# Rows of the first two token sets: ten a head beside the routing in four buffers, the turn at unit 24, and a third weight buffer from the first query on

## The chip, the cores and the metric

The kernel runs on one core of one Trainium2 chip. The core has TensorE (matrix products), VectorE, ScalarE and GpSimd (elementwise work), SyncE (which issues DMAs here), and 16 DMA engines that serve all queues. The metric is the device time of one execution in microseconds, the median of several runs; lower is better.

## The reference, cut to what matters

One decoder layer on 512 tokens of width 2048: a mixing part (mLSTM and RWKV-7 branches), then a retrieval part, which is what the change touches. All arithmetic is float32.

```
q = (xt @ w_query).reshape(NT, PEER_HEADS, 2, D_KEY // 2)
s = einsum('nhpd,pkd->nhpk', q, sub_keys)
v1, i1 = top_k(s[:, :, 0], 16); v2, i2 = top_k(s[:, :, 1], 16)
cand = v1[..., :, None] + v2[..., None, :]
best, ci = top_k(cand, 16)                    # 8 heads x 16 = 128 experts a token
idx = e1 * 128 + e2;  gate = softmax(best)
act = gelu(einsum('cd,ced->ce', xc, expert_u[ic]))
out = einsum('ce,ced->cd', gc * act, expert_v[ic])
```

There are 16384 experts, each one row of 2048 in `expert_u` and one in `expert_v`.

## The kernel before

**Two ways to the same sum.** 320 of the 512 tokens are computed densely: TensorE multiplies them with all rows of `expert_u`, streamed as units of 1 MB (128 x 2048), and later with all rows of `expert_v`; the gates of the chosen experts are spread into a dense table by products of one-hot matrices. The other 192 tokens ("sets": 128 first, then 64, whose 128 experts lie side by side on the partitions as 64 columns) are done by gathering: an indirect DMA fetches one row per partition (1 MB, `fetch`, `L686`), and VectorE multiplies it with the tokens and sums (`use`, `L1448`). The first set has 128 such rows, the second 64, and 192 more follow for `expert_v` (`L1451`).

**A unit of weights.** SyncE loads it into `raw` (two buffers, by `load_unit`), ScalarE copies it rounded into `wh` (`split_hi`, `L393`), GpSimd writes the remainder `raw - wh` into `wl` (`split_lo`, `L412`), and TensorE makes 48 products of it (`L417` to `L419`). A load waits until the unit two before it has its `wl`. `wh` and `wl` have two buffers each. In the values' stage a third buffer, `raw2`, is there already (`load_value`, `value_hi`, `value_lo`).

**The stages around the change.** First the routing: 8 heads of 8 units each (two query units with 512 columns, six with scores of 320 columns), in which VectorE finds the best 16 twice over the keys (`top16`, 4 tiles each), then over the candidates, and then computes `idx`. VectorE works on head h while TensorE is on head h+1. Then eight closing units; then 48 units of the gates, counted here from 0: in units 0 to 31 TensorE makes two gate products beside a unit's scores, in 32 to 47 one; then units 48 to 71 with scores alone; then the values.

**The order of the rows** is a table made before the program is built. The first 8 rows of heads 0 to 6 are fetched beside the routing: `EARLY_AT` says behind which unit's `wl` GpSimd issues which row of the head before, `EARLY_NOW`, `EARLY_KEYS` and `EARLY_NEXT` where VectorE uses them (at the end of a head's work, behind the first or second search of the next head's keys, behind its `idx`). Ten more (`TAIL`) go beside the closing units. The rest of the first set, 62 rows, is spread evenly over units 0 to 25 of the gates, the second set's 64 over units 28 to 66 (`fetches`). A row fetched in unit j is used in unit j+1 (`USED`). `J_TURN` is the unit in front of which the second set's tokens are turned into place by 16 transposes (`turn`).

**Row buffers.** Row n goes to the buffer whose last row is the oldest (`ROW_AT`), and `fetch(n)` waits until that row is used (`row_used`). Until unit 69 there are five: four quarters of `H`, whose contents are parked in memory meanwhile, and `rowb1`. GpSimd does everything in order: behind a fetch that waits stands the next unit's `wl`.

Of the kernel before, what the change touches and what calls it, by code (L numbers as in the profile page):

```python
# [26 lines left out]
P = 128  # L27
# [50 lines left out]
J_TURN, W_GROUP = 28, 21  # L78
# [19 lines left out]
EARLY, TAIL = 8, 10  # L98
EARLY_ALL = EARLY * (HEADS - 1)
EARLY_AT = {2: (0, 1), 3: (2, 3), 4: (4,), 5: (5,), 6: (6,), 7: (7,)}  # L100
EARLY_NOW, EARLY_KEYS, EARLY_NEXT = range(0, 4), ((), ()), range(4, EARLY)
# [22 lines left out]
R_GATED = F_REST - 5  # L124
# [52 lines left out]
def build(nc, stream, lora_w, params, x_t, keys_t, u_rows, v_rows, out_t):  # L177
# [14 lines left out]
    with ctx:  # L192
# [113 lines left out]
        rows_low = [stage[1][:, NKEYS - D // GT:, :].rearrange("p e t -> p (e t)"), sb("rowb1", [P, D])[:, :]]  # L306
# [14 lines left out]
        raw_v = raw + [sb("raw2", [P, 2048])]  # L321
# [3 lines left out]
        def row_buffer(n):  # L325
            b = ROW_AT[n]
            return rows_low[b] if b == 1 else quarter_h(max(b - 1, 0)) if FETCHED_AT[n] < J_BACK else rows_low[0] if b == 0 else rows_high[b - ROWS_LOW][:, :]
# [69 lines left out]
        def load_value(sp, k):  # L397
            sp.wait_ge(w_lo, U_PEER + k - 1 if k < 2 else U_PEER if k == 2 else U_PEER + k - 2)
            sp.dma_start(raw_v[k % 3][:, :], stream[U_PEER + k]).then_inc(w_loaded[k % 3], 16)

        def value_hi(act, k):
            act.wait_ge(w_loaded[k % 3], 16 * (k // 3 + 1) + (8 * U_PEER if k % 3 < 2 else 0))
            act.wait_ge(w_used, U_PEER + k - 1)
            act.activation(wh[k % 2][:, :], raw_v[k % 3][:, :], ACT.Copy).then_inc(w_hi, 1)  # L404

        def value_lo(pool, k):
            pool.wait_ge(w_hi, U_PEER + k + 1)
            pool.tensor_tensor(wl[k % 2][:, :], raw_v[k % 3][:, :], wh[k % 2][:, :].bitcast(F32), ALU.subtract).then_inc(w_lo, 1)  # L408
# [104 lines left out]
        def _(sp):  # L513
# [75 lines left out]
            for n in range(U_PEER - 8, U_PEER):  # L589
                load_unit(sp, n, n % 2)  # L590

            def load_values(g, s, ahead=True, first=False):

                for c in range(NC4):
                    load_value(sp, NC4 * g + c)
# [18 lines left out]
        def _(pool):  # L614
# [74 lines left out]
            for h in range(HEADS):  # L689
                for c in range(PER_HEAD):  # L690
                    split_lo(pool, U_QUERY + PER_HEAD * h + c, c % 2)
                    for i in EARLY_AT.get(c, ()) if h else ():
                        if i == 0:
                            pool.wait_ge(sets_ready, h + 1)
                            pool.wait_ge(xg_ready, 1)
                        if EARLY * (h - 1) + i >= 0:
                            fetch(EARLY * (h - 1) + i)
            for m, n in enumerate(range(U_ROUTED, score_unit(SC_GATES))):
                split_lo(pool, n, n % 2)
# [12 lines left out]
            for j in range(F_ALL):  # L712
                split_lo(pool, score_unit(SC_GATES) + j, j % 2)
                for n in FETCHED[j]:
# [6 lines left out]
                    if j >= J_BACK:  # L721
                        pool.wait_ge(gates_stored[1], 16 + 8 * GB)
# [21 lines left out]
        def _(act):  # L744
# [312 lines left out]
            with act.Fori(1, HEADS) as h:  # L1057
                act_route(h)
# [87 lines left out]
            for c in range(NC4):  # L1146
# [9 lines left out]
                if c < 2:  # L1156
                    value_hi(act, NC4 * g + c + 2)
# [977 lines left out]
```

## Time and profile before

| what | us |
| --- | --- |
| median of 3 runs | 4069.86 (4068.22 to 4072.91) |
| the profiled execution | 4066.02 |
| its span, first to last instruction | 4063.9 |
| TensorE busy in the span | 3865.1 (95%) |
| VectorE busy | 2448.9 (60%) |
| GpSimd busy | 2352.7 (58%) |
| ScalarE busy | 1338.7 (33%) |
| moved by DMA | 958.97 MB, 236 GB/s on average |

Times in the rows are counted from the span's start. PE is TensorE, DVE is VectorE, ACT is ScalarE, POOL is GpSimd, SP is SyncE. A bracket at the end of a timeline row tells how long the engine idled before the instruction and whose end it waited for. PEclk is the granted clock of TensorE as a share of the full one. The mean clock of the whole span was 0.983.

### The profile page before, as it was taken

The numbers are of one execution on the slowest core, as the hardware profiler recorded it, in microseconds if no ns is written. First come the engines' busy times: TensorE is split into PE (matmuls) and PEld (weight loads), VectorE is DVE, ScalarE is ACT, GpSimd is POOL, SyncE is SP. The second block draws the span as 40 slices with busy tenths as digits, with TensorE's granted clock in tenths as the row PEclk, the third lists the DMA queues.
The fourth block names the chain that finished last, engine by engine and source line by source line (L and its number), as shares of the span: only waits on it lengthen the run. The fifth ranks groups of instructions, "written<-read, shape, count | busy, mean of one in ns | idle before, by whom it ended". The sixth has DMA issues, their size and how long they took to land.

```text
span 4063.9 us, 67270 instructions
## 1 busy us (share of the span) xinstructions
PE 3865.1 (95%) x27521; PEld 3420.8 (84%) x27521; DVE 2448.9 (60%) x3532; ACT 1338.7 (33%) x1380; POOL 2352.7 (58%) x994
## 2 busy tenths in 40 slices
PE   7999999999999999989999989999988999999997
PEld 5777777777778777869999989899988999999997
DVE  4343344433473555146878789986446777776776
ACT  4332233322332222123333334443233333333333
POOL 5332233322333344436666676667778999998995
PEclk8999999999999999989999999999999999999999
DMA  3222222222222344235676789999989999998994
GB/s 116 103 77 82 89 87 84 82 89 82 83 98 99 110 147 161 97 122 217 257 277 259 276 334 421 421 359 369 371 327 406 405 398 407 399 406 326 415 406 175
DMA packets 216723, 958.97 MB, mean 236 GB/s; under 512 B 18328, under 2 KB 92312, under 8 KB 114352
## 3 DMA queue, kind: packets, MB, share of 16 engines
q1 hardware_dynamic: 126832, 478.30, 32.1%
q0 software_dynamic: 55296, 402.68, 24.0%
q10 hardware_dynamic: 34368, 74.69, 4.7%
q8 instruction: 175, 2.87, 0.3%
q14 instruction: 52, 0.43, 0.0%
HBM read 891.01 MB, written 64.52 MB: 235 GB/s over the span
## 4 chain that ended last, share of the span: by engine, by line
PE 64%; POOL 11%; DMA 10%; DVE 7%; issue 3%; ACT 2%; SPq 1%; ACTq 0%; POOLq 0%; DVEq 0%
PE ps L417 17%; PE ps L419 16%; PE ps L418 16%; POOL wl L408 6%; DMA rowb<-v_rows,idx 4%; DMA raw<-stream 3%; POOL wl L412 3%; PE ps L1706 2%; PE ps L2029 2%; DVE ps L1451 2%; PE ps L2031 1%; PE ps L2030 1%; DVE H L1448 1%; DMA stage<-v_rows,idx 1%; POOL rowb L686 1%
## 5 line engine op out<-in xcount | busy, mean ns | idle before, releaser
L412 POOL TENSOR_TENSOR wl<-raw,wh 128x2048 fp32r<-128x2048 f32 x268 | 1242.7, 4637 | 1441.8 <-ACT wh L393 1440.6
L417 PE MATMUL ps<-xh,wh 128*128 128x320 f32 (+1 forms) x3904 | 1420.8, 364 | 87.3 <-POOL wl L412 62.3
L419 PE MATMUL ps<-xh,wl 128*128 128x320 f32 (+1 forms) x3904 | 1375.0, 352 | 0.0
L418 PE MATMUL ps<-xl,wh 128*128 128x320 f32 (+1 forms) x3904 | 1374.6, 352 | 0.0
L417 PEld LDWEIGHTS ps<-xh,wh 128*128 128x128 f32 x3904 | 742.1, 190 | 192.4 <-issue 66.8
L393 ACT ACTIVATE wh<-raw 128x2048 fp32r<-128x2048 f32 x270 | 517.1, 1915 | 939.6 <-PE ps L419 737.9
L419 PEld LDWEIGHTS ps<-xh,wl 128*128 128x128 f32 x3904 | 741.5, 190 | 83.0
L418 PEld LDWEIGHTS ps<-xl,wh 128*128 128x128 f32 x3904 | 742.9, 190 | 81.2 <-issue 7.7
L2029 PE MATMUL ps<-gah,wh 128*128 128x320 f32 x2048 | 645.7, 315 | 55.3 <-POOL wl L408 23.7
L2031 PE MATMUL ps<-gah,wl 128*128 128x320 f32 x2048 | 634.7, 310 | 0.0
L2030 PE MATMUL ps<-gal,wh 128*128 128x320 f32 x2048 | 634.6, 310 | 0.0
L408 POOL TENSOR_TENSOR wl<-raw,wh 128x2048 fp32r<-128x2048 f32 x128 | 590.7, 4615 | 65.9 <-ACT wh L404 62.8
L2029 PEld LDWEIGHTS ps<-gah,wh 128*128 128x128 f32 x2048 | 386.6, 189 | 79.0 <-POOL wl L408 34.0
L404 ACT ACTIVATE wh<-raw 128x2048 fp32r<-128x2048 f32 x126 | 241.5, 1917 | 557.3 <-PE ps L2031 467.0
L1451 DVE SCALAR_TENSOR_TENSOR ps<-rowb,coef,ps 128x2048 f32<-128x2048 f32 x151 | 355.2, 2352 | 104.9 <-DMA rowb<-v_rows,idx 103.5
L1448 DVE SCALAR_TENSOR_TENSOR H<-H,ps 128x2048 f32<-128x2048 f32 x153 | 346.8, 2283 | 106.9 <-DMA H<-u_rows,idx 106.4
L2030 PEld LDWEIGHTS ps<-gal,wh 128*128 128x128 f32 x2048 | 386.9, 189 | 0.0
L2031 PEld LDWEIGHTS ps<-gah,wl 128*128 128x128 f32 x2048 | 386.6, 189 | 0.0
L1535 DVE TENSOR_TENSOR H<-ps,H 128x320 f32<-128x320 f32 x512 | 236.8, 485 | 117.3 <-PE ps L2031 113.1
L686 POOL DMA_INDIRECT H<-u_rows,idx x153 | 146.1, 955 | 87.3 <-DVE H L1448 58.7
L686 POOL DMA_INDIRECT rowb<-v_rows,idx x151 | 145.5, 964 | 34.5 <-issue 26.4
L1082 ACT ACTIVATE stage<-ps 128x512 f32<-128x512 f32 x80 | 90.6, 1132 | 165.7 <-PE ps L1980 147.9
(334 smaller groups left out, 3986.6 us busy)
## 6 DMA issues: line engine op xcount, KB each, us to landing
raw<-stream SPq DMA_DIRECT2D x396, 1024.0 KB
gelu_scratch<-preb ACTq DMA_DIRECT2D x128, 160.0 KB
gates_scratch<-stage ACTq DMA_DIRECT2D x10, 2048.0 KB
gt<-gates_scratch SPq DMA_DIRECT2D x32, 640.0 KB
act<-gelu_scratch SPq DMA_DIRECT2D x32, 640.0 KB
mergegate_scratch<-sgb ACTq DMA_DIRECT2D x32, 256.0 KB, 2.0
sgm<-mergegate_scratch SPq DMA_DIRECT2D x32, 256.0 KB, 2.7
h_in<-x_t SPq DMA_DIRECT2D x4, 1024.0 KB, 7.8
```

Source lines behind the costliest of these rows:

```text
L393: act.activation(wh[s][:, :], raw[s][:, :], ACT.Copy).then_inc(w_hi, 1)
L408: pool.tensor_tensor(wl[k % 2][:, :], raw_v[k % 3][:, :], wh[k % 2][:, :].bitcast(F32), ALU.subtract).then_inc(w_lo, 1)
L412: pool.tensor_tensor(wl[s][:, :], raw[s][:, :], wh[s][:, :].bitcast(F32), ALU.subtract).then_inc(w_lo, 1)
L417: pe.matmul(dst, w_h, h[:, kx, lo:], start=start, stop=False)
L418: pe.matmul(dst, w_h, l[:, kx, lo:], start=False, stop=False)
L419: return pe.matmul(dst, w_l, h[:, kx, lo:], start=False, stop=stop)
L686: pool.indirect_dma_start(row_buffer(n), None, u_rows if n < ALL else v_rows, bass.IndirectOffsetOnAxis(ap=idx[:, slot(n):slot(n) + 1], ax ...
L1448: dve.scalar_tensor_tensor(b, b, 1.0, xg, ALU.mult, ALU.mult, accum_out=dots[:, slot(n):slot(n) + 1]).then_inc(row_used, 1)
L1451: dve.scalar_tensor_tensor(xg, b, coef[:, slot(n):slot(n) + 1], xg, ALU.mult, ALU.add).then_inc(row_used, 1)
L2029: pe.matmul(dst, w_h, gah[s][:, e, :], start=e == 0, stop=False)
L2030: pe.matmul(dst, w_h, gal[s][:, e, :], start=False, stop=False)
L2031: last = pe.matmul(dst, w_l, gah[s][:, e, :], start=False, stop=e == GE - 1)
```

## The change

- `EARLY` goes from 8 to 10: rows 0 to 9 of each of the first seven heads are fetched and used beside the routing, 70 in place of 56. Row 4 is now used between the two searches of the keys, rows 5 and 6 behind the second, rows 7 to 9 behind `idx`.
- All rows before unit 69 go through four buffers, the quarters of `H` (homes 0, 2, 3, 4). `rowb1` is used from unit 69 on.
- The third weight buffer `raw2` takes the place in memory where `rowb1` was, and all units from the first query on use three buffers in turn: `load_late`, `late_hi`, `late_lo`. A load waits until the unit three before it has its `wl`.
- `J_TURN` goes from 28 to 24: the remaining 48 rows of the first set are spread over units 0 to 21, the turn stands in front of unit 24, and the second set's 64 rows are spread over units 24 to 66.
- ScalarE's and SyncE's loops over heads and gates are written out, since the buffer in turn is a constant of each unit. From unit 69 on a fetch waits for both gate stores.

The rows of the gates' table at the places where four buffers meet the order (row: unit of its fetch; the row whose use it waits for: the unit of that use): 84: 1; 80: 1. 93: 5; 89: 5. 95: 6; 91: 6. 106: 11; 102: 11. 108: 12; 104: 12. 117: 16; 113: 16. 119: 17; 115: 17. In all other units, and everywhere in the table of before, the row waited for is used in an earlier unit.

```diff
@@ module level
-J_TURN, W_GROUP = 28, 21
+J_TURN, W_GROUP = 24, 21
-EARLY, TAIL = 8, 10
+EARLY, TAIL = 10, 10
-EARLY_AT = {2: (0, 1), 3: (2, 3), 4: (4,), 5: (5,), 6: (6,), 7: (7,)}
-EARLY_NOW, EARLY_KEYS, EARLY_NEXT = range(0, 4), ((), ()), range(4, EARLY)
+EARLY_AT = {1: (-1,), 2: (0, 1), 3: (2, 3), 4: (4, 5, 6), 5: (7,), 6: (8,)}
+EARLY_NOW, EARLY_KEYS, EARLY_NEXT = range(0, 4), ((4,), (5, 6)), range(7, EARLY)
-    homes = range(ROWS_LOW if J_BACK <= FETCHED_AT[n] < J_HIGH else ROWS)
+    homes = (0, 2, 3, 4) if FETCHED_AT[n] < J_BACK else (0, 1) if FETCHED_AT[n] < J_HIGH else range(ROWS)
@@ tiles
-        rows_low = [stage[1][:, NKEYS - D // GT:, :].rearrange("p e t -> p (e t)"), sb("rowb1", [P, D])[:, :]]
+        row_0 = stage[1][:, NKEYS - D // GT:, :].rearrange("p e t -> p (e t)")
+        raw_late = raw + [sb("raw2", [P, 2048])]
...
-        raw_v = raw + [sb("raw2", [P, 2048])]
+        row_1 = sb("rowb1", [P, D])
@@ weights, in place of load_value, value_hi and value_lo
+        def load_late(sp, n):
+            k = n - U_QUERY
+            sp.wait_ge(w_lo, n - 1 if k < 2 else U_QUERY if k == 2 else n - 2)
+            sp.dma_start(raw_late[k % 3][:, :], stream[n]).then_inc(w_loaded[k % 3], 16)
+
+        def late_hi(act, n):
+            k = n - U_QUERY
+            act.wait_ge(w_loaded[k % 3], 16 * (k // 3 + 1) + (8 * U_QUERY if k % 3 < 2 else 0))
+            act.wait_ge(w_used, n - 1)
+            act.activation(wh[n % 2][:, :], raw_late[k % 3][:, :], ACT.Copy).then_inc(w_hi, 1)
+
+        def late_lo(pool, n):
+            pool.wait_ge(w_hi, n + 1)
+            pool.tensor_tensor(wl[n % 2][:, :], raw_late[(n - U_QUERY) % 3][:, :], wh[n % 2][:, :].bitcast(F32), ALU.subtract).then_inc(w_lo, 1)
@@ SyncE
-            with sp.Fori(0, (U_PEER - U_QUERY) // 2 - 4) as h:
-                for c in range(2):
-                    load_unit(sp, U_QUERY + 2 * h + c, c)
+            for n in range(U_QUERY, U_PEER - LOADS_LAST):
+                load_late(sp, n)
@@ GpSimd
-                    split_lo(pool, U_QUERY + PER_HEAD * h + c, c % 2)
+                    late_lo(pool, U_QUERY + PER_HEAD * h + c)
...
                     if j >= J_BACK:
-                        pool.wait_ge(gates_stored[1], 16 + 8 * GB)
+                        for s in range(2):
+                            pool.wait_ge(gates_stored[s], 16 + 8 * GB)
@@ ScalarE
-                split_hi(act, n + 2, s if w is None else w)
+                late_hi(act, n + 2)
...
-            with act.Fori(1, HEADS) as h:
+            for h in range(1, HEADS):
                 act_route(h)
```

GpSimd in the third head of the routing, from its second unit's `wl` on, before (an `L412` is one unit's `wl`, an `L686` a fetch of rows):

```order
L412 TENSOR_TENSOR wl1<-raw1,wh1 128x2048
L412 TENSOR_TENSOR wl0<-raw0,wh0 128x2048
L686 DMA H<-u_rows,idx 128x2048 x2
L412 TENSOR_TENSOR wl1<-raw1,wh1 128x2048
L686 DMA H<-u_rows,idx 128x2048
L686 DMA rowb1<-u_rows,idx 128x2048
L412 TENSOR_TENSOR wl0<-raw0,wh0 128x2048
L686 DMA H<-u_rows,idx 128x2048
L412 TENSOR_TENSOR wl1<-raw1,wh1 128x2048
L686 DMA H<-u_rows,idx 128x2048
L412 TENSOR_TENSOR wl0<-raw0,wh0 128x2048
L686 DMA H<-u_rows,idx 128x2048
```

and now (the same are `L411` and `L688`):

```order
L411 TENSOR_TENSOR wl1<-raw2,wh1 128x2048
L688 DMA H<-u_rows,idx 128x2048
L411 TENSOR_TENSOR wl0<-raw0,wh0 128x2048
L688 DMA H<-u_rows,idx 128x2048 x2
L411 TENSOR_TENSOR wl1<-raw1,wh1 128x2048
L688 DMA H<-u_rows,idx 128x2048 x2
L411 TENSOR_TENSOR wl0<-raw2,wh0 128x2048
L688 DMA H<-u_rows,idx 128x2048 x3
L411 TENSOR_TENSOR wl1<-raw0,wh1 128x2048
L688 DMA H<-u_rows,idx 128x2048
L411 TENSOR_TENSOR wl0<-raw1,wh0 128x2048
L688 DMA H<-u_rows,idx 128x2048
```

One row of the head before stands behind the second unit, the fifth unit has three fetches in place of one ahead of the sixth unit's `wl`, the weights take `raw0`, `raw1` and `raw2` in turn, and every row goes to `H`.

VectorE between the first and the second search of the keys in the second head, before (`L1458` ends the weights of the head before, `L1431` begins the second search):

```order
L1456 TENSOR_REDUCE sm<-ex 128x4
L1457 RECIPROCAL sm<-sm 128x4
L1458 TENSOR_TENSOR EG<-ex,sm 128x4x16
L1431 MAX ps<-ssb 128x8
L1433 MAX_INDEX i<-ps,ssb 128x8
```

and now:

```order
L1459 TENSOR_REDUCE sm<-ex 128x4
L1460 RECIPROCAL sm<-sm 128x4
L1461 TENSOR_TENSOR EG<-ex,sm 128x4x16
L1451 SCALAR_TENSOR_TENSOR H,dots<-H,ps 128x2048
L1434 MAX ps<-ssb 128x8
L1436 MAX_INDEX i<-ps,ssb 128x8
```

One row (`L1451` in the changed text) stands between the two; two more stand behind the second search, ahead of the candidates.

GpSimd in units 4 to 6 of the gates, before:

```order
L412 TENSOR_TENSOR wl0<-raw0,wh0 128x2048
L686 DMA rowb1<-u_rows,idx 128x2048
L686 DMA H<-u_rows,idx 128x2048
L412 TENSOR_TENSOR wl1<-raw1,wh1 128x2048
L686 DMA H<-u_rows,idx 128x2048 x3
L412 TENSOR_TENSOR wl0<-raw0,wh0 128x2048
L686 DMA rowb1<-u_rows,idx 128x2048
L686 DMA H<-u_rows,idx 128x2048
```

and now:

```order
L411 TENSOR_TENSOR wl0<-raw1,wh0 128x2048
L688 DMA H<-u_rows,idx 128x2048 x2
L411 TENSOR_TENSOR wl1<-raw2,wh1 128x2048
L688 DMA H<-u_rows,idx 128x2048 x3
L411 TENSOR_TENSOR wl0<-raw0,wh0 128x2048
L688 DMA H<-u_rows,idx 128x2048 x2
```

Both have seven rows in three units here; what is other is the buffer each goes to, and with it the row whose use it waits for.

## Rows read from the trace of the kernel before

**Rows 1.** Windows by stage: stretch, us, busy us of engines (instructions), clock, DMA share, GB/s
```profile
1905.00:2322.00 417.00, 417.00 (x2524) 390.34 (x2523) 339.75 (x936) 139.86 (x132) 280.57 (x101) 1.00 0.72 269
2401.00:2639.00 238.00, 218.14 (x1535) 214.26 (x1533) 212.29 (x352) 110.09 (x98) 164.61 (x82) 0.98 1.01 417
2639.00:3014.00 375.00, 346.77 (x2337) 343.89 (x2338) 224.96 (x295) 130.12 (x116) 263.27 (x113) 0.96 0.93 364
3014.00:3097.00 83.00, 70.78 (x458) 69.69 (x457) 39.22 (x37) 28.45 (x35) 60.53 (x30) 0.94 0.91 357
```

**Rows 2.** Timeline of VectorE, heads: start, us, instruction, [idle before <- releaser]
```profile
2038.90 0.29 DVE L1431 MAX8 v<-ssb 128x8 f32<-128x128 f32 x1 [0.77 <-ACT ssb L1048]
2094.96 2.29 DVE L1448 SCALAR_TENSOR_TENSOR H<-H,ps 128x2048 f32<-128x2048 f32 x1
2097.17 2.28 DVE L1448 SCALAR_TENSOR_TENSOR H<-H,ps 128x2048 f32<-128x2048 f32 x1
2105.48 0.29 DVE L1431 MAX8 v<-ssb 128x8 f32<-128x128 f32 x1 [1.52 <-ACT ssb L1048]
2348.19 0.18 DVE L1492 SCALAR_TENSOR_TENSOR idx<-EG 128x16 uint32<-128x16 f32 x1
```

**Rows 3.** Timeline of GpSimd in one head
```profile
2101.57 0.96 POOL L686 DMA_INDIRECT H<-u_rows,idx  x1
2103.83 4.64 POOL L412 TENSOR_TENSOR wl<-raw,wh 128x2048 fp32r<-128x2048 f32 x1 [1.30 <-ACT wh L393]
```

**Rows 4.** Timeline of ScalarE in the same head
```profile
2117.72 1.92 ACT L393 ACTIVATE wh<-raw 128x2048 fp32r<-128x2048 f32 x1 [4.45 <-PE ps L419]
2124.76 1.92 ACT L393 ACTIVATE wh<-raw 128x2048 fp32r<-128x2048 f32 x1 [4.80 <-PE ps L419]
```

**Rows 5.** Timeline of TensorE, five places
```profile
2356.63 0.39 PE L417 MATMUL ps<-xh,wh 128*128 128x320 f32 x1 [3.88 <-ACT preb L1025]
2411.14 1.05 PE L1980 MATMUL ps<-oh 128*128 128x128 f32 x8
2419.97 1.05 PE L1980 MATMUL ps<-oh 128*128 128x128 f32 x8
2428.90 0.41 PE L417 MATMUL ps<-xh,wh 128*128 128x320 f32 x1 [1.70 <-POOL wl L412]
2742.23 0.41 PE L417 MATMUL ps<-xh,wh 128*128 128x320 f32 x1 [3.37 <-POOL wl L412]
```

**Rows 6.** Timeline of GpSimd in the gates
```profile
2421.09 0.94 POOL L686 DMA_INDIRECT H<-u_rows,idx  x1 [3.46 <-DVE H L1448]
2424.25 4.59 POOL L412 TENSOR_TENSOR wl<-raw,wh 128x2048 fp32r<-128x2048 f32 x1
```

**Rows 7.** Timeline of VectorE in the gates
```profile
2416.32 0.08 DVE L1448 DVE_READ_ACCUMULATOR rowb<-rowb,ps 128x1 f32 x1
2420.73 2.28 DVE L1448 SCALAR_TENSOR_TENSOR H<-H,ps 128x2048 f32<-128x2048 f32 x1
```

**Rows 8.** Waits of GpSimd, 2401 to 2639 us: total, times, longest
```profile
POOL H L686 <- DVE H L1448: 48.5, 22, 4.4
```

**Rows 9.** Waits of GpSimd, 2700 to 3014 us
```profile
POOL rowb L686 <- DVE H L1448: 0.5, 2, 0.3
```

**Rows 10.** Waits of TensorE, 2401 to 2639 us, then 2639 to 3014 us
```profile
PE ps L417 <- POOL wl L412: 13.4, 9, 3.9
PE ps L417 <- POOL wl L412: 31.8, 9, 7.3
```

**Rows 11.** Waits of ScalarE, 2639 to 3014 us
```profile
ACT wh L393 <- DMA raw<-stream: 83.7, 15, 12.3
```

**Rows 12.** Windows behind two waits of TensorE
```profile
2428.00:2448.00 20.00, 19.10 (x138) 19.10 (x139) 19.10 (x33) 9.45 (x9) 15.13 (x9) 1.00 0.99 381
2742.00:2758.00 16.00, 15.77 (x101) 15.77 (x102) 9.31 (x16) 5.66 (x6) 11.53 (x6) 0.89 0.90 349
```

More of the change, by code:

```diff
@@ L122 @@
 LAST_IN_H = max(n for n in range(2 * ALL) if FETCHED_AT[n] < J_BACK)
-R_GATED = F_REST - 5
+R_GATED, LOADS_LAST = F_REST - 5, 8
 def score_unit(e):
@@ L326, in row_buffer @@
             b = ROW_AT[n]
-            return rows_low[b] if b == 1 else quarter_h(max(b - 1, 0)) if FETCHED_AT[n] < J_BACK else rows_low[0] if b == 0 else rows_high[b - ROWS_LOW][:, :]
+            return quarter_h(max(b - 1, 0)) if FETCHED_AT[n] < J_BACK else row_0 if b == 0 else row_1[:, :] if b == 1 else rows_high[b - ROWS_LOW][:, :]
         gt, act_, gah, gal = (gt_0, gt_1), (act_0, act_1), (gah_0, gah_1), (gal_0, gal_1)
@@ L395, in build @@
         slot = lambda n: column[n] if n < ALL else n - ALL
[L397 to L408, printed above, removed]
+        def load_late(sp, n):
[10 more added lines that the diff above has]
+            pool.tensor_tensor(wl[n % 2][:, :], raw_late[(n - U_QUERY) % 3][:, :], wh[n % 2][:, :].bitcast(F32), ALU.subtract).then_inc(w_lo, 1)
         def split_lo(pool, n, s):
@@ L588, in _ @@
             load_group(0, 0)
-            for n in range(U_PEER - 8, U_PEER):
-                load_unit(sp, n, n % 2)
+            for n in range(U_PEER - LOADS_LAST, U_PEER):
+                load_late(sp, n)
             def load_values(g, s, ahead=True, first=False):
                 for c in range(NC4):
-                    load_value(sp, NC4 * g + c)
+                    load_late(sp, U_PEER + NC4 * g + c)
                     if c == 3 and ahead:
@@ L698, in _ @@
             for m, n in enumerate(range(U_ROUTED, score_unit(SC_GATES))):
-                split_lo(pool, n, n % 2)
+                late_lo(pool, n)
                 for i in EARLY_AT.get(m, ()):
@@ L712, in _ @@
             for j in range(F_ALL):
-                split_lo(pool, score_unit(SC_GATES) + j, j % 2)
+                late_lo(pool, score_unit(SC_GATES) + j)
                 for n in FETCHED[j]:
@@ L729, in _ @@
                 g, c = divmod(k, NC4)
-                value_lo(pool, k)
+                late_lo(pool, U_PEER + k)
                 if k == 1:
@@ L1018, in _, with act_ahead @@
                 act.dma_start(h_d[c], quarter_h(c)).then_inc(h_moved[c], 16)
-            def act_ahead(e, s, n, w=None):
+            def act_ahead(e, s, n):
                 act.wait_ge(w_used, n + 1)
-                split_hi(act, n + 2, s if w is None else w)
+                late_hi(act, n + 2)
                 act.wait_ge(pre_stored[s], 8 * e + 16 - 8 * s)
@@ L1033, in act_route @@
                 n = U_QUERY + PER_HEAD * h
-                score = lambda i: act_ahead(SC_HEAD * h + i, i % 2, n + SCORE_PLACE[i], SCORE_PLACE[i] % 2)
+                score = lambda i: act_ahead(SC_HEAD * h + i, i % 2, n + SCORE_PLACE[i])
                 for c in range(2):
                     act.wait_ge(w_used, n + 2 * c + 1)
-                    split_hi(act, n + 2 * c + 2, 0)
+                    late_hi(act, n + 2 * c + 2)
                     if not first:
@@ L1089, in _ @@
             per = GT // OH
-            with act.Fori(0, GATES_TWO // per) as b:
+            for b in range(GATES_TWO // per):
                 for s in range(2):
                     act_gates(2 * b + s, s, per // 2, per // 2 * (2 * b + s))
-            with act.Fori(GATES_TWO // per, GB // 2) as b:
+            for b in range(GATES_TWO // per, GB // 2):
                 for s in range(2):
@@ L1124, in act_values @@
                         act_halves(g + 1, 1 - s, e)
-                    value_hi(act, NC4 * g + c + 2)
+                    late_hi(act, U_PEER + NC4 * g + c + 2)
                     if then and c == 2:
@@ L1156, in _ @@
                 if c < 2:
-                    value_hi(act, NC4 * g + c + 2)
+                    late_hi(act, U_PEER + NC4 * g + c + 2)
             act.wait_ge(var_ready, 3)
```

## The prediction

> **What bounds the kernel now.** I read the windows by stage first, then who waits for whom in each stage, then the timelines around the longest waits. The change touches 1905 us to 3097 us of the span; before and after it the instructions are the same. TensorE is the engine that sets the end, so a stage is worth what TensorE idles in it, plus what it loses at the lower of its two clocks.
>
> [rows 1] give four stages. The routing heads (1905 to 2322 us): TensorE busy without a gap, clock 1.00, DMA share 0.72. The first 24 units of the gates (2401 to 2639 us): 218 of 238 us busy, DMA share 1.01 at 417 GB/s. From there to the last units (2639 to 3014 us): 347 of 375 us, clock 0.96, share 0.93. The hand-over to the values (3014 to 3097 us): 71 of 83.
>
> What each stage could be at best: a unit of 320 columns takes 7.04 us [rows 4], and two gate products in it make it 8.83 us (2419.97 - 2411.14, [rows 5]), so one costs 0.9 us and makes it 7.94. The first 24 units then need 24 x 8.83 = 212 us and take 238: 26 us over. Units 24 to 66 need 8 x 8.83 + 16 x 7.94 + 19 x 7.04 = 331 us, 2 us for the turn, and take 375: 42 us over. There TensorE waits 31.8 us for wl [rows 10] and loses 0.04 x 375 = 15 us of clock, which explains it. Behind wl stands ScalarE, which waited 83.7 us for raw from DMA [rows 11]. In the first 24 units it is otherwise: TensorE's 13.4 us of waiting for wl [rows 10] come from GpSimd, which waits 48.5 us (22 times) for VectorE to free a row buffer [rows 8] before it may go on to the next wl.
>
> **Routing with ten rows a head: +24 us.** Two rows more a head, of 2.21 us each (2097.17 - 2094.96, [rows 2]). One head lasts 66.58 us (2105.48 - 2038.90) and VectorE idles 1.52 us in the one shown, so it works 65.06 us; with 4.42 us more it is 69.48, 2.9 us longer than TensorE's head. Whether this reaches TensorE is read on GpSimd. The seventh row of a head (number 6) is now fetched behind the fifth unit's wl, in four buffers, so it waits for row 2, the third of the four that VectorE does last in its loop. That row would now be done at 2094.96 + 4.42 + 3 x 2.21 = 2106.0; the fetch takes 1.0, wl 4.6 [rows 3], together 2111.8. TensorE starts that unit at 2117.72 - 7.04 = 2110.7 [rows 4]. So the 2.2 us of slack (wl started at 2103.83) are gone in the first full head, and from then on TensorE goes at VectorE's pace: six heads (1 to 6) x 2.9 = 17.4 us later for VectorE's last loop. Behind the waiting fetch on GpSimd stands wl, and TensorE waits for that. The waits are 1 to 2 us each; a wait of 1.70 us [rows 5] was followed by a full clock [rows 12], so I add none.
>
> In the eight units behind the heads, the second of the closing ten rows reuses the buffer of a row used just after the last idx. idx stood at 2348.19 + 0.17 [rows 2]; now the 17.4 and 3 rows x 2.21 later, at 2372.5; one row (2.2), 0.4, the fetch 0.9 and wl 4.6 make 2380.6 for a unit that began at 2356.63 [rows 5]. The units behind it have their rows in step and keep the distance: +24. Lower end 14: the other heads' idle time is partly more than 1.52 us, and half of what the closing units lose is hidden. Upper end 29, with 5 us of low clock behind the long wait.
>
> **The first 24 units of the gates: +17 us.** 48 rows instead of 62 here, but four buffers instead of five. I went through the table unit by unit: a fetch waits for the row four before it, and that row is used one unit after its own fetch. With five buffers the row waited for always belongs to an earlier unit. With four, in units 1, 5, 6, 11, 12, 16 and 17 the last fetch waits for the first row of the same unit (in unit 5, row 93 takes the buffer of 89, fetched in unit 4 and used in 5). What this costs, from unit 1 of before: its first gate product is at 2411.14, 1.75 behind its start, so it starts at 2409.4; VectorE has used the first row at 2416.32 [rows 7], 6.9 later. A fetch follows 0.36 behind the row's end (2421.09 against 2420.73, [rows 6, 7]), takes 0.95, and wl 4.6: 12.8 us after the start, where TensorE wants it after 8.83. So 4.0 us a time, 7 x 4.0 = 28 us. Each is longer than the 3.37 us wait at 2742.23, behind which 0.11 x 16 us = 1.8 us of clock went [rows 5, 12]; that is the nearest, and 7 x 1.8 = 13. Before's 26 us of excess hold 2 to 3 us that no wait explains, which stay. Sum 28 + 13 + 2.5 = 43 in place of 26: +17. At the cheap end half of the waits hide and no clock falls, 14 + 2.5 - 26 = -10; at the dear end the clock costs twice as much, +30. The DMA is no limit any more: 72 MB of rows and weights at 1.05 MB each, with stores 92 MB, in 255 us are 360 GB/s against the 417 GB/s seen.
>
> **Units 24 to 66: -29 us.** A third raw buffer lets the load of a unit start one unit (7.04 us or more) sooner. All nine waits for wl here are at most 7.3 us long, so on latency alone all go, with their clock: 375 would become 331 + 2 + 2 = 335. What is late next is the bandwidth: 64 rows over 43 units instead of 39, so 1.49 a unit; (1 + 1.49) x 1.05 + 0.16 MB of stores = 2.78 MB in 7.04 us = 395 GB/s. The window of before moved 364 GB/s at a share of 0.93, which would be 391 at full share; the gates' window 417 at 1.01, so 413. The need lies between the two, and I leave 10 us for bursts: 346, -29. Ends: -40 (nothing lost) and -10 (the share of 1 is reached and the waits only move).
>
> [...]
>
> The four buffers cost nothing here: the fetches of before waited 0.5 us for rows in all of this stretch [rows 9], and with 1.49 rows a unit the row waited for is a unit old or more.
>
> **The rest: -1 us.** The hand-over keeps its largest wait (9 us for the fourth unit of the values), since that load still stands behind a group load that waits for the last score. The wait on both gate stores adds nothing: they end 20 units earlier. Unrolled loops on ScalarE and SyncE stay at nothing beside their waits; moving the turn to unit 24 moves its 6 us of VectorE work with the rows, as before. Ends -14 and +2.
>
> **Sum.** +24 + 17 - 29 - 1 = +11 us. The profiled execution took 4066.0 us, its span 4063.9, the median of the runs 4069.9. So 4077 for such an execution, 4081 for a median.
>
> **The rivals.** A: the third buffer gives everything back. DMA keeps 395 GB/s, the term is -40, and the earlier loads take the 9 us wait of the hand-over and 4 of the 5 us of clock there (0.06 x 83, [rows 1]) along (-13). Then 24 + 17 - 40 - 13 = -12, 4058. For it: all waits there end on DMA; against it: a share of 0.93 already. Decides at: the DMA share stays under 1 in 2850 to 3014 us. B: VectorE's lag does not reach TensorE, because fetches of the next head find their buffers free; routing costs only the 7 us of the closing units, sum 11 - 17 = -6, 4064. Against it: the 2.2 us of slack above. C, worse than forecast: the DMA is full in units 24 to 66, which then only give back 10 us, sum +30, 4100; for it, the 391 GB/s. D: that the ten rows do not lighten the gates is excluded, the table has 48.
>
> **Chances.** The forecast 0.42, of which 0.30 slower and 0.12 within the bound; A 0.22 (0.14 faster, 0.08 same); B 0.16 (0.08, 0.08); C 0.20, slower. A change under 0.2% (8 us) can't be told from none. Faster 0.22, same 0.28, slower 0.50. The range takes in most of A and half of C: 4055 to 4100; the forecast's own is 4068 to 4094.
>
> **What would show it.** Right: in the routing TensorE waits 1 to 2 us twice a head for wl and the heads are 69.5 us apart; seven waits of about 4 us in the gates at units 2, 6, 7, 12, 13, 17, 18; unit 24 starts some 41 us later than 2639 us; between it and unit 67 lie about 346 us, with next to no wait of ScalarE for raw. Wrong: heads still 66.6 us apart, fetches in the gates that wait no more than before, or ScalarE still waiting for raw by tens of us behind unit 24.

## The result and the profile after

The changed kernel takes 4080.1 us (median of 18 executions, 4077.3 to 4085.0) against 4069.6 us (18 executions of the kernel before, 4062.2 to 4082.7): a ratio of 1.0025, interval 1.0018 to 1.0032, so 10 us slower. 4081 was predicted. The profiled execution of after took 4084.85 us (span 4083.1), 4.8 over its median, the one of before 3.6 under its own. So the two traces lie 19 us apart and the medians 10; 8 us of any difference between these two traces are not the change.

The windows of after, stage by stage, answer to [rows 1] (same columns):

```profile
1905.00:2322.00 417.00, 400.20 (x2338) 371.21 (x2338) 355.97 (x887) 130.16 (x124) 270.14 (x104) 0.98 0.75 277
2425.00:2680.00 255.00, 228.16 (x1560) 226.22 (x1559) 204.25 (x340) 107.29 (x95) 155.68 (x72) 0.95 0.93 360
2680.00:3030.00 350.00, 346.02 (x2410) 344.70 (x2409) 214.42 (x292) 138.06 (x124) 267.22 (x113) 1.00 0.95 378
3030.00:3110.00 80.00, 69.24 (x442) 67.94 (x441) 38.24 (x38) 26.30 (x33) 58.48 (x27) 0.94 0.91 351
```

TensorE lost its full pace in the routing and in the first units of the gates (clock 0.98 and 0.95, busy 96% and 89%), and got it back behind the turn (1.00, 99%). The table gives the lengths of stages in every profile here, from GpSimd's `wl` of one unit to that of another (found by counting these instructions; the first is the same early unit in all, at 1895.1 to 1900.8 us).

| profile | routing, to gate unit 0 | units 0-23 | units 24-66 | unit 67 to the end |
| --- | --- | --- | --- | --- |
| before | 498.6 | 238.8 | 374.6 | 1054.7 |
| after | 532.9 | 249.5 | 341.8 | 1061.1 |
| e_anchor_psum | 531.8 | 251.9 | 339.6 | 1058.3 |
| e_row6_later | 532.9 | 251.8 | 338.2 | 1057.7 |
| e_turn_26 | 532.9 | 216.6 | 342.0 | 1058.9 |
| e_two_raw | 533.5 | 251.9 | 365.7 | 1059.9 |
| e_no_hold | 515.1 | 249.5 | 338.3 | 1059.8 |
| e_no_hold_26 | 515.2 | 217.4 | 345.9 | 1057.5 |
| e_rows_alone | 529.7 | 218.9 | 366.9 | 1063.4 |
| e_raw_alone | 501.4 | 317.7 | 354.6 | 1057.1 |
| e_tail_spread | 505.9 | 228.3 | 344.7 | 1061.6 |
| e_nine_rows | 501.7 | 243.8 | 349.8 | 1058.4 |

After less before: +34, +11, -33, +6. A `wl` can be ready some time before TensorE takes it up (unit 24's ended at 2684.87 us in after, and TensorE started the unit at 2688.9), so these are not TensorE's own stages. The prediction's stages of before end where TensorE starts a unit; TensorE starts unit 0 at 2400.5 us before and 2435.5 after, unit 24 at 2639.1 and 2688.9, unit 67 (counted back from the next unit) at 3014.2 and 3027.1: +35, +15, -37, +6. The last column is the same code in before and e_rows_alone, and they lie 9 us apart (1054.7 and 1063.4); over the kernels with the third buffer used in all units it goes from 1057.1 to 1061.6. So its +6 can't be told from scatter.

**The routing.** VectorE in the third head of after (its timeline; [rows 2] shows the same engine before), with GpSimd beside it:

```profile
2019.65 3.13 DVE L1484 TENSOR_TENSOR ex<-best 128x64 f32<-128x64 f32 x1
2022.70 0.18 DVE L1485 TENSOR_SCALAR chi<-ci 128x64 uint32<-128x64 uint32 x1
2025.93 0.18 DVE L1495 SCALAR_TENSOR_TENSOR idx<-EG 128x16 uint32<-128x16 f32 x1
2097.77 0.17 DVE L1495 SCALAR_TENSOR_TENSOR idx<-EG 128x16 uint32<-128x16 f32 x1
```

```profile
2018.09 4.61 POOL L411 TENSOR_TENSOR wl<-raw,wh 128x2048 fp32r<-128x2048 f32 x1 [5.44 <-ACT wh L407]
2048.07 0.94 POOL L688 DMA_INDIRECT H<-u_rows,idx  x1 [1.27 <-DVE H L1451]
2049.03 4.54 POOL L411 TENSOR_TENSOR wl<-raw,wh 128x2048 fp32r<-128x2048 f32 x1
```

```profile
2053.62 0.41 PE L420 MATMUL ps<-xh,wh 128*128 128x320 f32 x1 [3.13 <-POOL wl L411]
```

The two `idx` are 71.8 us apart; before it was 66.6. The seventh row's fetch (2048.07) waits for VectorE, the `wl` behind it comes late, and TensorE (last row) waits 3.13 us. The first row is what I had not foreseen: 64 elements a partition take 3.13 us, and end at 2022.78 with the `wl` that ends at 2018.09 + 4.61 = 2022.70. In heads 1 to 6 this instruction took 3.02, 3.13, 3.92, 3.53, 3.18 and 3.90 us, 20.7 us together; in heads 1 to 6 of before 0.22 or 0.23 us each, with no `wl` beside it. I call this a hold: VectorE's instruction lasts until GpSimd's is over, and the profile shows it as busy, not as waiting. Not every instruction that reads and writes SBUF alone is held. Beside the same `wl` this one took its usual time:

```profile
2018.54 0.43 DVE L1440 MAX8 best<-crep 128x8 f32<-128x256 f32 x1
```

**The first gate units.** GpSimd's timeline, then TensorE's:

```profile
2451.73 0.93 POOL L688 DMA_INDIRECT H<-u_rows,idx  x1 [7.03 <-DVE H L1451]
2452.67 4.57 POOL L411 TENSOR_TENSOR wl<-raw,wh 128x2048 fp32r<-128x2048 f32 x1
```

```profile
2457.29 0.42 PE L420 MATMUL ps<-xh,wh 128*128 128x320 f32 x1 [3.86 <-POOL wl L411]
```

Waits of 2425 to 2680 us (total, times, longest), which answer to [rows 8, 10]:

```profile
POOL H L688 <- DVE H L1451: 81.6, 24, 7.9
PE ps L420 <- POOL wl L411: 26.8, 7, 3.9
```

**Behind the turn**, 2680 to 3030 us, the answer to [rows 9 to 11]:

```profile
ACT wh L407 <- DMA raw<-stream: 11.0, 2, 8.3
PE ps L420 <- POOL wl L411: 3.8, 2, 3.2
POOL H L688 <- DVE H L1451: 2.4, 5, 1.2
```

ScalarE waits 11.0 us for raw weights instead of 83.7, TensorE 3.8 for `wl` instead of 31.8.

### The profile page after: what moved, and what is told of

It reads as the page before. It is cut to its first block, busy times and chain, and to the rows that moved or that the text cites. A ratio compares the mean times of both kernels' runs of the same rounds, so it can differ in the third digit from the quotient of the medians.

```text
span 4083.1 us, 66272 instructions
## 1 busy us (share of the span) xinstructions
PE 3879.2 (95%) x27521; PEld 3431.0 (84%) x27521; DVE 2461.6 (60%) x3532; ACT 1339.7 (33%) x1380; POOL 2351.1 (58%) x994
## 4 chain that ended last, share of the span: by engine, by line
PE 57%; DVE 15%; DMA 10%; POOL 10%; issue 4%; ACT 2%; SPq 1%; DVEq 0%; ACTq 0%; POOLq 0%
PE ps L420 15%; PE ps L422 14%; PE ps L421 14%; POOL wl L411 7%; DMA rowb<-v_rows,idx 5%; DMA raw<-stream 4%; DVE H L1451 4%; PE ps L1709 2%; PE ps L1983 2%; DVE ps L1454 2%; ACT wh L407 1%; PE ps L2032 1%; PE ps L2034 1%; PE ps L2033 1%; POOL rowb L688 1%
## 5 line engine op out<-in xcount | busy, mean ns | idle before, releaser
L420 PE MATMUL ps<-xh,wh 128*128 128x320 f32 (+1 forms) x3904 | 1422.4, 364 | 96.7 <-POOL wl L411 68.7
L411 POOL TENSOR_TENSOR wl<-raw,wh 128x2048 fp32r<-128x2048 f32 x272 | 1253.8, 4610 | 306.6 <-ACT wh L407 291.3
L1451 DVE SCALAR_TENSOR_TENSOR H<-H,ps 128x2048 f32<-128x2048 f32 x192 | 434.7, 2283 | 129.3 <-DMA H<-u_rows,idx 127.2
L688 POOL DMA_INDIRECT H<-u_rows,idx x192 | 182.2, 949 | 209.1 <-DVE H L1451 157.9
L688 POOL DMA_INDIRECT rowb<-v_rows,idx x152 | 146.6, 964 | 32.6 <-issue 26.9
```

What stands on the lines that cost most here:

```text
L411: pool.tensor_tensor(wl[n % 2][:, :], raw_late[(n - U_QUERY) % 3][:, :], wh[n % 2][:, :].bitcast(F32), ALU.subtract).then_inc(w_lo, 1)
L420: pe.matmul(dst, w_h, h[:, kx, lo:], start=start, stop=False)
L688: pool.indirect_dma_start(row_buffer(n), None, u_rows if n < ALL else v_rows, bass.IndirectOffsetOnAxis(ap=idx[:, slot(n):slot(n) + 1], ax ...
L1451: dve.scalar_tensor_tensor(b, b, 1.0, xg, ALU.mult, ALU.mult, accum_out=dots[:, slot(n):slot(n) + 1]).then_inc(row_used, 1)
```

## The experiments

My theory after the result: VectorE's loop sets the pace of the routing, three microseconds a head of it are a hold by GpSimd; the seven waits in the gates come from a buffer used twice in one unit; the third weight buffer gives back what lies behind the turn. The first four kernels take these one by one, each against the changed kernel at 4080.1.

**e_turn_26**

```diff
-J_TURN, W_GROUP = 24, 21
+J_TURN, W_GROUP = 26, 21
```

> The changed kernel, with the second set turned at unit 26 of the gates instead of 24: the 48 rows of the first set lie over 24 units, exactly two a unit, and no fetch waits for a row that is used in its own unit. Theory S (the seven waits of 3.85 us each and the seven stretches at half clock, 12 us together, come from the row buffer used twice in a unit): all seven waits go, the clock of that stretch goes from 0.95 to 0.99 or more, and the gates' first units give back 27 + 12 = 39 us, of which the DMA takes some back, because the same 92 MB in 220 us would be 417 GB/s, the most seen in any window: 4045 to 4055. Rival D (these units are bound by DMA at a share of 0.93, and the waits only show it): waits for raw on ScalarE take the place of the waits for rows, the time falls by less than 10 us, 4070 to 4081.

Measured: 4049.9 us, ratio to before 0.9954 (0.9941 to 0.9968), 30 us faster than after. Waits and window of these units:

```profile
POOL H L688 <- DVE H L1451: 47.2, 22, 4.1
PE ps L420 <- POOL wl L411: 2.2, 5, 1.1
```

```profile
2425.00:2645.00 220.00, 217.78 (x1566) 216.34 (x1565) 195.04 (x332) 108.63 (x97) 155.36 (x71) 1.00 0.98 400
```

Theory S holds: 48 rows over 24 units, two in each, instead of 48 over 22. GpSimd still waits 22 times, 47.2 us in all, but TensorE only 2.2 us. Units 0 to 23 take 216.6 us, 33 less, and 4.6 over the 212 that two gate products a unit need (by TensorE's own starts 37 less, 1.7 of them the turn, which now stands two units later). In 2440 to 2640 us the DMA ran at a share of 1.01 and 413 GB/s, and ScalarE never waited for raw weights; VectorE waited 5.5 us for rows, 1.4 us at most. Rival D falls.

**e_two_raw**

```diff
-            sp.wait_ge(w_lo, n - 1 if k < 2 else U_QUERY if k == 2 else n - 2)
+            sp.wait_ge(w_lo, n - 1 if n < U_PEER + 2 else n - 2)
```

> The changed kernel, in which a load of weights before the values is issued one unit later, as if there were two buffers for raw weights (the values keep three). Theory T (the third buffer is what gave back 37 us in units 24 to 66): those units go from 338 back to 368 to 378 us with waits of ScalarE for raw of tens of us, the routing and the first 24 units stay within 3 us, the time is 4110 (4103 to 4118). Rival N (most of it came from the rows, 1.49 a unit instead of 1.64): those units stay under 350 us, the time under 4092.

Measured: 4114.3 us, 1.0113 (1.0097 to 1.0128), 34 us over after by the medians, 26 by the two traces. Waits of ScalarE, 2680 to 3055 us:

```profile
ACT wh L407 <- DMA raw<-stream: 50.0, 11, 12.7
```

Theory T holds for the time. In the trace units 24 to 66 take 24 us more, 365.7 in place of 341.8, and 362 in place of 338 by TensorE's starts: more than rival N's 350, but short of the 368 to 378 expected. They do not go all the way back to the 374.6 of before, so about 9 of the 33 us that the change gave back there are the thinner rows.

**e_row6_later**

```diff
-EARLY_AT = {1: (-1,), 2: (0, 1), 3: (2, 3), 4: (4, 5, 6), 5: (7,), 6: (8,)}
+EARLY_AT = {1: (-1,), 2: (0, 1), 3: (2, 3), 4: (4, 5), 5: (6, 7), 6: (8,)}
```

> The changed kernel, with the fetch of the seventh row of a head (number 6) moved from behind the fifth unit's wl to behind the sixth's. In the changed kernel TensorE waits 3.13 us in every head for the wl behind that fetch, and loses about 1.7 us of clock behind it. Theory V (VectorE's loop of 71.8 us sets the pace, and the fetch is only the place where it reaches TensorE): the 3.13 us wait goes or moves, the heads stay within 1 us of 71.8, time 4072 to 4082. Rival F (the wait for the row is itself what costs): the heads fall to 67 to 68 us, the time by 20 to 30 us, to 4050 to 4060.

Measured: 4081.9 us, 1.0036 (1.0022 to 1.0049), no gain. TensorE's waits of one head are now two:

```profile
2119.61 0.42 PE L420 MATMUL ps<-xh,wh 128*128 128x320 f32 x1 [0.98 <-POOL wl L411]
2136.54 0.42 PE L420 MATMUL ps<-xh,wh 128*128 128x320 f32 x1 [2.58 <-POOL wl L411]
```

The 3.13 us have become 0.98 in the same unit and 2.58 two units later, and the routing lasts 532.9 us as before the edit. The place of the fetch does not matter; VectorE's loop does. Rival F falls.

**e_anchor_psum**

```diff
+                step(dve.tensor_copy(v2_ps[:, :, 0:1], best[:, :, 0:1]))
-                dve.tensor_tensor(ex[:, :, :], best[:, :, :], best[:, :, 0:1].to_broadcast([P, TT, TOPK]), ALU.subtract)...
+                dve.tensor_tensor(ex[:, :, :], best[:, :, :], v2_ps[:, :, 0:1].to_broadcast([P, TT, TOPK]), ALU.subtract)...
```

> The changed kernel, with one instruction more in each routing head: the largest score of each set is copied to PSUM (about 0.2 us on VectorE), and the subtraction that makes ex reads it there, so that it has one input in SBUF instead of two. In the changed kernel this subtraction lasts 3.0 to 3.9 us instead of 0.2 in each of heads 1 to 6, 20.7 us in all, and ends each time within 0.1 us of the end of GpSimd's wl beside it. Theory P (VectorE is held until GpSimd's instruction is over, because both of its inputs lie in SBUF, and VectorE's 71.8 us loop sets the pace of the routing): ex takes 0.25 us, the next two instructions of the loop stay at 0.2, the heads are 69.1 us apart, the gates begin 15 to 20 us earlier, the time is 4062 (4058 to 4066). Rival R (the hold passes on to the shift and the mask behind it, or TensorE does not follow VectorE): heads within 0.5 us of 71.8, time 4077 to 4083.

Measured: 4079.0 us, 1.0025 (1.0016 to 1.0034), nothing gained. The timeline of VectorE says why:

```profile
2016.73 0.22 DVE L1485 TENSOR_TENSOR ex<-best,ps 128x64 f32<-128x64 f32 x1
2016.87 3.11 DVE L1486 TENSOR_SCALAR chi<-ci 128x64 uint32<-128x64 uint32 x1
```

The subtraction is free of the hold, and the shift behind it, which reads and writes SBUF alone, has it instead. GpSimd's `wl` ran from 2015.29 to 2019.93. This was the first half of rival R: the price passed on to the next instruction of the kind. So the next kernel took both kinds away.

**e_no_hold**: as e_anchor_psum, and

```diff
+            chi = bank(6)[:, 336:336 + 2 * TT * TOPK].bitcast(U32).rearrange("p (c t k) -> p c t k", c=2, t=TT)
-                                               iota_route.unsqueeze(1).to_broadcast([P, TOPK, TOPK]), ALU.is_equal))
+                                               iota16[:, :].unsqueeze(1).to_broadcast([P, TOPK, TOPK]), ALU.is_equal))
```

> The changed kernel, in which neither the subtraction that makes ex nor the shift and the mask behind it (chi) has all its operands in SBUF: the largest scores are copied to PSUM (0.2 us a head), chi is written to PSUM, and the compare that reads it takes its numbers from SBUF instead. When only the subtraction was changed, the hold of 2.3 to 3.5 us passed on to the shift, to the end of GpSimd's wl. [...] Rival R (the pace comes from the row waits on GpSimd as well, and they take the time back): heads at 70.5 us or more, 4072 to 4080.

Measured: 4062.5 us, 0.9991 (0.9980 to 1.0002), 17.6 us under after. VectorE's instructions of the same place, and TensorE's waits of one head:

```profile
2014.55 0.22 DVE L1486 TENSOR_TENSOR ex<-best,ps 128x64 f32<-128x64 f32 x1
2014.68 0.22 DVE L1487 TENSOR_SCALAR ps<-ci 128x64 uint32<-128x64 uint32 x1
2017.99 0.18 DVE L1497 SCALAR_TENSOR_TENSOR idx<-EG 128x16 uint32<-128x16 f32 x1
```

```profile
2045.76 0.41 PE L420 MATMUL ps<-xh,wh 128*128 128x320 f32 x1 [1.40 <-POOL wl L411]
2060.61 0.41 PE L420 MATMUL ps<-xh,wh 128*128 128x320 f32 x1 [0.50 <-POOL wl L411]
```

GpSimd's `wl` at 2012.38 ran to 2017.00, beside both instructions, and held neither; nor did it hold the mask behind them, 0.23 us at 2014.94. From 1949.19 to 2361.13 six heads pass, 68.7 us each; the routing is 17.8 us shorter. Theory P of e_anchor_psum (a loop free of the hold, heads 69.1 us apart, 4062 us) holds here, and rival R falls.

**e_no_hold_26**: both edits together.

> The same as the kernel without the hold, and with the turn at unit 26, two rows a unit. If the two places are independent, their gains add: 4050 less what the hold costs, 4032 (4027 to 4040). Rival: the DMA has no room, and the routing's earlier end is lost in the gates: 4043 or more.

Measured: 4033.2 us, 0.9908 (0.9893 to 0.9923), 36 us under the median of the kernel before beside it (4068.9) and 47 under after. This is the fastest of all. Routing 515.2 and units 0 to 23 217.4 us: the gains add. Units 24 to 66 took 345.9, four more than in e_turn_26.

**e_rows_alone**: the kernel before with `EARLY = 10`, the change's two lines of places for the rows, and `J_TURN = 24`; five row buffers, two for weights.

> The kernel before with one part of the change alone: ten rows a head and the turn at unit 24, with five row buffers and two buffers for weights. No fetch waits for a row used in its own unit. By my sum the routing costs what it costs in the changed kernel or up to 5 us a head less where the seventh row's wait goes (it now waits for row 1, done 2.2 us earlier); theory V (VectorE's loop sets the pace, holds included) says the gates begin 30 to 36 us later than before. Units 0 to 23 of the gates fall from 239 to 216 to 225 us (DMA at 92 MB); units 24 to 66 stay at 366 us, as with two buffers for weights in the changed kernel. Time 4070 + 33 - 18 - 9 = 4076 (4068 to 4086). Rival: with five buffers the routing loses under 20 us, time under 4064.

Measured: 4077.9 us, 1.0016 (1.0005 to 1.0028). Routing +31, units 0 to 23 -20, units 24 to 66 -8 against before, +9 in the medians; each of these stages came out within 2 us of its term in the sum. The two traces lie 16 us apart, since two stretches with unchanged code add 4 us ahead of the table's first unit and 9 behind unit 67. The rows of units 0 to 23 are fetched in the same units as in the changed kernel, but into five buffers: no fetch waits for a row of its own unit, and the stage takes 218.9 us where four buffers take 249.5. Waits of ScalarE, 2645 to 3014 us:

```profile
ACT wh L393 <- DMA raw<-stream: 72.5, 14, 11.7
```

The hold is here too, and the heads show its price: where nothing was held, `idx` came 68.8 us after the last one, and where `ex` took 0.74 and 1.05 us, 68.7 and 69.3 us; where a hold lasted over 4 us (the mask 4.55, `ex` 4.68), it came 72.5 and 72.9 us after.

**e_raw_alone**: the changed kernel with `EARLY = 8`, the rows' places of before and `J_TURN = 28`.

> The changed kernel with the rows as before (eight a head, 62 rows over the first 26 units of the gates, the turn at unit 28), in four buffers, and with the third buffer for weights. The gates begin within 3 us of before. With 2.38 rows a unit, ten of the 26 units have three fetches, and 20 of the 26 make a fetch wait for a row used in their own unit. Theory S (a row buffer used twice in a unit is what costs, 3.85 us and 1.7 us of clock each): 20 x 5.5 = 110 us less the 26 us of excess that it replaces, units 0 to 27 take 350 us or more in place of 275, units 28 to 66 some 310 in place of 338, time 4115 (4095 to 4140). Rival L (the third buffer lets the weights arrive early enough to hide most of it): under 4080.

Measured: 4131.3 us, 1.0163 (1.0146 to 1.0180), the slowest. Waits of 2400 to 2760 us, and the window:

```profile
POOL H L688 <- DVE H L1451: 146.4, 32, 8.7
PE ps L420 <- POOL wl L411: 73.0, 19, 5.0
```

```profile
2400.00:2760.00 360.00, 286.98 (x1792) 281.85 (x1791) 248.99 (x408) 124.39 (x111) 188.26 (x91) 0.89 0.81 311
```

19 waits of 3.84 us and a clock of 0.89: theory S again (the table of this kernel has 19 fetches that wait for a row of their own unit, not the 20 expected), at nearly three times the dose. The window moves 311 GB/s where before moved 417, so DMA has room and the row buffers are what lacks. Units 28 to 66, counted like those of the table, take 313.9 us, where before, with the same rows, took 338.3: the third weight buffer is worth 24 us here too.

**e_tail_spread**: e_no_hold_26 with

```diff
-                if 2 <= m < 2 + TAIL // 2:
-                    for i in range(2):
-                        fetch(EARLY_ALL + 2 * (m - 2) + i)
+                for i in {2: (0,), 3: (1,), 4: (2, 3), 5: (4, 5), 6: (6, 7), 7: (8, 9)}.get(m, ()):
+                    fetch(EARLY_ALL + i)
```

> The kernel without the hold and with the turn at unit 26, in which the ten closing rows are fetched one behind the third and one behind the fourth of the eight closing units, then two behind each of the last four (instead of two behind each of the third to the seventh). There the second closing fetch waited 6.45 us on GpSimd for a row used behind the last idx, and TensorE 5.77 us for the wl behind it, then 1.94 us more. Theory W (that wait is an order on GpSimd that asks for the row too early, in a stretch where VectorE is not the pace): the 5.77 us wait goes, waits of 2 to 3 us at most come behind it, the gates begin 4 to 8 us earlier, time 4027 (4023 to 4031). Rival V (VectorE's lag of the heads comes out in these units whatever the order): the gates begin within 2 us of where they did, time 4030 to 4036.

Measured: 4038.4 us, 0.9939 (0.9925 to 0.9953), against 0.9908 without the edit: slower. In e_no_hold_26 and in this kernel, TensorE:

```profile
2370.13 0.60 PE L420 MATMUL ps<-xh,wh 128*128 128x320 f32 x1 [5.77 <-POOL wl L411]
```

```profile
2418.81 2.07 PE L1984 MATMUL ps<-oh 128*128 128x128 f32 x8 [10.04 <-DVE oh L1521]
```

The 5.77 us wait went, the gates' first `wl` came 8.8 us earlier, and TensorE then waited 10.04 us for VectorE's one-hot matrices, which stand behind the last closing row. VectorE did not lag here. It waited for rows to land, in the longest case:

```profile
2401.72 2.29 DVE L1451 SCALAR_TENSOR_TENSOR H<-H,ps 128x2048 f32<-128x2048 f32 x1 [5.22 <-DMA H<-u_rows,idx]
```

Its six waits of this kind in the closing units are 12.7 us together, where in e_no_hold_26 four such waits are 10.1, and it ends the last closing row at 2416.5 us, where in that run it ends it at 2411.4. So theory W was wrong: it asked only when GpSimd would be free, and left out that rows fetched later land later, and that VectorE has to use the last one before its one-hot matrices. Of rival V, the place came out (TensorE's first gate product is 1.4 us later), not its reason and not its time. The window around the wait shows a lower clock besides. By the records it begins in the wait and lasts 5.7 us beyond its end, which is 2.9 us of TensorE's work:

```profile
2408.00:2428.00 20.00, 9.96 (x54) 9.70 (x53) 12.24 (x25) 3.34 (x4) 7.35 (x4) 0.66 0.87 361
```

**e_nine_rows**: e_no_hold with `EARLY = 9`, `J_TURN = 28`, and one row less behind the second search of the keys (row 5 alone there, rows 6 to 8 behind `idx`).

> The kernel without the hold with nine rows a head instead of ten, 55 rows over the first 26 units of the gates and the turn at unit 28. VectorE's loop is 2.2 us shorter, at the pace of TensorE: heads 66.6 to 67.0 us apart, the gates begin 12 to 15 us earlier than with ten. Theory G (the gates are at their DMA limit, and a row buffer used twice in a unit costs 5.5 us): 7 rows more are 7.3 MB at 415 GB/s, 5 us over what two units more give, five fetches wait for a row of their own unit (up to 27 us), and units 28 to 66 carry 64 rows in 39 instead of 41 units (up to 10 us): 4033 - 13 + 5 + 20 + 5 = 4050 (4040 to 4060). Rival: the shorter heads are the larger term, 4035 or less.

Measured: 4053.3 us, 0.9971 (0.9960 to 0.9981). Waits of 2405 to 2682 us:

```profile
POOL H L688 <- DVE H L1452: 73.9, 26, 7.9
PE ps L420 <- POOL wl L411: 20.7, 5, 5.3
```

The routing gains 13.5 us on e_no_hold_26, units 0 to 23 lose 26.4, with five waits for `wl`, the number of fetches that meet a row of their own unit. Theory G holds in size, the rival (4035 or less) falls; the bandwidth part was not told apart.

## Why the prediction was right, and where a term was off

**Routing, +24 predicted, +34 in the trace (+35 by TensorE's starts).** The step that was mis-sized is "VectorE idles 1.52 us in the one shown, so it works 65.06 us; with 4.42 us more it is 69.48". The pace by VectorE was right (e_row6_later), but 4.42 us more move the loop against GpSimd's, so that `ex` falls beside a `wl` in heads 1 to 6. The hold is 17.8 us of the 34 (e_no_hold). What is left, 16.5, is the step as predicted, with 68.7 us a head, two waits of 1.4 and 0.5 us, a clock of 1.00, and 6 x 2.1 = 12.5 us for the heads and 4 for the closing units, where 17.4 and 7 stood. "The waits are 1 to 2 us each ... so I add none" came true only without the hold; with it they were 3.13 us and the clock fell behind each. Two windows of 3.5 us from the wait's end, after (3.13 us) and e_no_hold (1.40 us):

```profile
2053.60:2057.10 3.50, 3.48 (x17) 3.48 (x18) 2.35 (x12) 0.00 (x0) 3.36 (x2) 0.71 1.03 410
```

```profile
2045.70:2049.20 3.50, 3.44 (x23) 3.44 (x24) 2.34 (x12) 0.71 (x2) 3.32 (x3) 1.00 1.00 376
```

The hold could have been read beforehand, and I did not look for it. It stands in the trace of before in the last head, on the mask: 4.51 us for the work of 0.2, to the end of the `wl`. In the first head (number 0) it stands on `ex`, 1.12 us.

```profile
2340.64 0.19 DVE L1482 TENSOR_SCALAR chi<-ci 128x64 uint32<-128x64 uint32 x1
2340.86 4.51 DVE L1483 TENSOR_SCALAR chi<-ci 128x64 uint32<-128x64 uint32 x1
```

```profile
2340.62 4.70 POOL L412 TENSOR_TENSOR wl<-raw,wh 128x2048 fp32r<-128x2048 f32 x1 [2.42 <-ACT wh L393]
```

Outside the routing there are about thirty more, nearly all ahead of it. This one takes 0.75 us alone, and the `wl` beside it ran from 1201.82 to 1206.86:

```profile
1202.53 4.88 DVE L1324 SCALAR_TENSOR_TENSOR cacc<-pc,par,cacc 128x512 f32<-128x512 f32 x1
```

What those cost the kernel was not measured.

Which instructions are held, the traces show for these: the subtraction with two inputs in SBUF was (3.02 to 3.92 us in heads 1 to 6 of after), the shift and the mask, one source, from SBUF to SBUF, were (3.11 us in e_anchor_psum, 4.51 in before), with an operand in PSUM none of the three was (0.22, 0.22 and 0.23 us in e_no_hold), and the `MAX8` from SBUF to SBUF was not (0.43). What sets `MAX8` apart from the shift and the mask, no run here shows.

**First 24 gate units, +17 predicted, +15 by TensorE's starts.** The seven waits stood at units 2, 6, 7, 12, 13, 17 and 18, as predicted, of 3.67 to 3.88 us where 4.0 was worked out: 26.8 us for 28. Seven stretches at half clock (0.50 granted, 3.4 us each) lost 12 us by the clock's records, for 13. The turn, which the prediction counted in the next stage, takes 1.7 more, since it now stands ahead of unit 24. That is 253 us with the 212 that the units need, and the stage took 253.3. Unit 24 starts 50 us later than before, where the prediction had 41, because of the routing. Between the `wl` rows the stage is only 11 us longer, since at unit 24 TensorE stood further behind `wl` than before (4.0 us behind its end; before, at 2639.05 and 2639.1, under 0.1). The window moves the 360 GB/s that were worked out.

**Units 24 to 66, -29 predicted, -37 by TensorE's starts, -33 between the `wl` rows.** TensorE starts unit 24 at 2688.9 and unit 67 at 3027.1, 338 us, 340 with the turn, where 346 was forecast; 335 was the floor. The 10 us left for bursts were 5 too many: ScalarE waits for raw only twice. Two runs put 24 us of it on the third buffer, and e_two_raw leaves some 9 for the thinner rows. 389 GB/s in 2700 to 2980 us, at a share of 0.97, fit the need of 395. The 413 GB/s taken as the upper bound were too low: before moved 422 in 2440 to 2640 us.

**The rest, -1 predicted, +6 in this pair of traces.** The hand-over's wait of 9 us became one of 4.84 and one of 1.17, so the prediction that it would stay was wrong, and yet the stretch got no shorter. The +6 is within the scatter of like profiles (1054.7 and 1063.4 with the same code) and was not told apart.

**The sum.** +35 + 15 - 37 + 6 is the 19 us between the two traces; +10.5 is the change between the medians. The forecast had 11 us too little in the routing, 2 too much in the first gate units, 8 too little given back behind them and 7 too little in the rest. These errors partly cancel and leave 8 us, which is what the two profiled executions lie off their medians. So the mechanisms were right but for the hold, and the first gate units nearly to the microsecond; that the median was met within 1 us is luck. Rival B falls, since the lag does reach TensorE. C falls, since units 24 to 66 gave back far more than 10 us. Of A the DMA term came out between the forecast's -29 and A's -40 (-37, or -35 with the turn, at a share of 0.99 in 2850 to 3014 us), and its -13 at the hand-over did not come.

## What to carry to other kernels

A row buffer that was freed and filled again in the same unit put its consumer's delay in front of the `wl` queued behind the fetch: seven TensorE waits of 3.67 to 3.88 us in after, where with the turn at unit 26 five of 1.1 us at most were left. Count, in the table of rows, how many fetches wait for a row of their own unit, and move the spread by a unit or two before buying a buffer. When VectorE's loop is given more work, look where its small instructions fall beside GpSimd's long ones; look for any that last many times their usual time and end with GpSimd's, since the profile showed the holds here as busy (`ex` 3.02 to 3.92 us instead of 0.22). The three held here were freed by one operand in PSUM (0.22, 0.22 and 0.23 us), at the price of one copy of 0.17 us a head. Where VectorE was the pace, moving the wait only moved it (e_row6_later, 3.13 us became 0.98 and 2.58, and the routing stayed at 532.9); shorten such a loop or leave the order alone. Before a fetch is put later, ask who needs its row next (e_tail_spread, where a wait of 5.77 us went and one of 10.04 came).

## What the hardware showed unexpectedly

- A VectorE instruction of 0.2 us with two inputs in SBUF lasted up to 4.68 us (e_rows_alone) beside GpSimd's two-input `wl` of 4.6 us, and ended with it; with one of them in PSUM it lasted 0.22 us. Freed of the hold, it left it to the next instruction, a shift from SBUF to SBUF (3.11 us, e_anchor_psum). `MAX8`, from SBUF to SBUF too, was not held (0.43 us).
- Each TensorE wait of 3.67 us or more in the first gate units of the changed kernel was answered by a stretch at the lower clock (0.50), 3.4 us long in the records, 1.7 us lost; the waits of 1.4 us in the heads of e_no_hold by none. In between both are seen in the trace of before: a wait of 2.30 us (to 2912.48) was followed by the lower clock, one of 2.96 (to 2375.45) was not. At the wait of 10.04 us the lower clock lasted 13.65 us, 5.7 of them behind the wait.
- 413 GB/s at a DMA share of 1.01 for 200 us left TensorE 198 of 200 us busy (e_turn_26).
